# A two-layer hybrid decoder step: gate tiles two per ring slot, parameters begun under the first norm, page loads shared between two queues

## The diff under test

- **Gate tiles.** Two gate tiles share a ring slot (4 loads of 512 KB), and all four are issued before any page.
- **Pages.** Index pages half 1 go to another place and follow half 0 at once. Value pages stay on the sync queue (half 0 after the state mixer, half 1 after the first index score). Key pages, both halves, are loaded by GpSimd's queue, after its load of `y`.
- **Parameters.** Chunk 1 of layer 0 is loaded first of all and begun before the first norm, whose waiting time takes one more stage (`meanwhile`). Chunk 2 is computed right behind it, before VectorE's first scores, with transposes and taps after `w_in(3)` and `w_in(4)`. `choose(3)` then comes before the scans in both layers. Each chunk has its own parameter tile, and ScalarE copies the C part out. Both spills stand ahead of the loop over layers on GpSimd's queue.
- **Logits.** Block 2's logits lie in other places, so that two row groups wait only for the transposes of block 0. ScalarE does `exps(1)` before `y_evict(3)`.

```diff
-        Kd = [... ph[0:GC, 4096:...], cf[0:GC, 0:HG * 128] ...]
+        Kd = [... ph[0:GC, 4096:...], ph[0:GC, 2048:...], cf[0:GC, 0:HG * 128] ...]
+        pars = [t.rearrange("p (f e) -> p f e", e=HP) for t in (cut(HP * PAR_F), q[:, :, :].rearrange("p k t -> p (k t)")[:, 0:HP * PAR_F])]
+        Cc = cut(2 * HP * GC).rearrange("p (k e c) -> p k e c", k=2, e=HP)
...
+            if b == 2:
+                at = (0, 3072, 1024, 1792)[h % 4] + w * (h // 4)
+            else:
+                at = (1024 if b == 1 else 0) + w * h
# sync queue
-                for m in range(5):
-                    load(n + m, 512, io["w_glu_t"][l, GLU[m]])
+                for j in range(4):
+                    load(n + j, 1024, io["w_glu_t"][l, 2 * j:2 * j + 2].rearrange("m p c -> p m c"))
...
-                load_pages_x(l, 0, io["c_i"], pages_in[0])
+                load_pages_x(sp, l, 0, io["c_i"], pages_in[0])
+                sp.wait_ge(spill_bt, 32 * (2 * l + 2))
+                sp.wait_ge(spill_cp, 64 * (2 * l + 2))
+                sp.wait_ge(spill_e, 96 * (2 * l + 2))
+                sp.wait_ge(spill_tp, 32 * (2 * l + 2))
+                load_pages(sp, l, 1, pgI, io["c_i"], pages_in[1])
                 sp.wait_ge(core_done, 4 * l + 4)
                 sp.wait_ge(y_mm, 4 * l + 4)
-                load_pages(l, 1, pgI, io["c_i"], pages_in[1])
-                load_pages(l, 0, pgK, io["c_k"], pages_k[0])
-                load_pages(l, 0, pgV, io["c_v"], pages_v[0])
-                sp.wait_ge(si_mm, 2 * l + 2)
-                load_pages_x(l, 1, io["c_k"], pages_k[1])
-                load_pages(l, 1, pgI, io["c_v"], pages_v[1])
-                for m in range(5, 8):
-                    load(n + m, 512, io["w_glu_t"][l, GLU[m]])
+                load_pages(sp, l, 0, pgV, io["c_v"], pages_v[0])
+                sp.wait_ge(si_mm, 2 * l + 1)
+                load_pages_x(sp, l, 1, io["c_v"], pages_v[1])
# GpSimd queue
+            pool.dma_start(pars[0]..., io["ssm_t"][0, 0]).then_inc(par_in, 16)
             pool.wait_ge(x_in[KC // 2 - 2], 32)
...
-            pool.dma_start(ph[:, par_at:par_at + HP * PAR_F], io["ssm_t"][0, 0]).then_inc(par_in, 16)
+            pool.wait_ge(par_in, 16)
+            pool.dma_start(pars[1]..., io["ssm_t"][0, 1]).then_inc(par_in, 16)
             pool.wait_ge(f_ready, 1)
             pool.dma_start(fdram.ap(), frow[0:NH, :]...).then_inc(f_out, 16)
...
             spill(0, 0)
+            spill(0, 1)
+            pool.wait_ge(f_out, 16)
+            pool.wait_ge(spill_e, 96 * 2)
+            pool.dma_start(rbias[:, :, :], bass.AP(fdram, ...)).then_inc(rbias_in, 16)
...
             pool.dma_start(cat[:, 0:4, :], ydram.ap()...).then_inc(y_in, 16)
+            for r in range(2):
+                load_pages(pool, l, r, pgK[r], io["c_k"], pages_k[r])
# TensorE, layer 0
                 w_in(1)
                     tables()
-                w_in(2)
                     b_transposes(1)
-                w_in(3)
+                w_in(2)
                     kernel_taps(1, 2)
+                w_in(3)
+                    pe.wait_ge(kd_ready, 1)
+                    b_transposes(2)
                 w_in(4)
+                    pe.wait_ge(bt_ready, 2)
+                    kernel_taps(2, 2)
                 w_in(5)
# ScalarE
+            step_exp(1)
+            radius(1)
+            angle(1)
+            layer_norm(0)
...
                 y_evict(2)
                 pt_copies(0)
+                exps(1)
                 y_evict(3)
                 mixed_out(0)
-                exps(1)
# VectorE
+            early = params(1)
+            next(early)
+            next(early)
+            layer_norm(0, lambda: next(early))
...
+            for _ in early:
+                pass
+            for _ in params(2):
+                pass
...
+                        if b == 2 and t in (0, 2):
+                            dve.wait_ge(pt_mm, 20 * l + (2 if t == 0 else 6))
...
                 choose(2)
-                if l:
-                    choose(3)
+                choose(3)
                 scan(0)
                 scan(1)
```

More of the change, by code:

```diff
@@ L371, in bc, with load_pages, load_pages_x @@
             return t.to_broadcast(shape)
+        def load_pages(q_, l, r, dst, src, done):
+            with q_.Fori(0, 16) as i:
+                pg = q_.value_load(ptab[0:1, bass.ds(i + 16 * r, 1)], min_val=0, max_val=NPOOL - 1)
+                q_.dma_start(dst[:, bass.ds(i, 1), :], src[l, bass.ds(pg, 1), :, :].rearrange("o p c -> p o c")).then_inc(done, 16)
+        def load_pages_x(q_, l, r, src, done):
+            with q_.Fori(0, 4) as k:
+                for i in range(4):
+                    pg = q_.value_load(ptab[0:1, bass.ds(k * 4 + (16 * r + i), 1)], min_val=0, max_val=NPOOL - 1)
+                    q_.dma_start(acc[:, bass.ds(k + 4, 1), PAGE * i:PAGE * i + PAGE],
+                                 src[l, bass.ds(pg, 1), :, :].rearrange("o p c -> p o c")).then_inc(done, 16)
         block = ctx.enter_context(nc.Block())
@@ L385, in load @@
                     sp.wait_ge(jobs_begun, n - RING + 2)
[L386 to L398, removed]
+                dst = ring[:, n % RING, 0:cols]
+                if len(src.shape) == 3:
+                    dst = dst.rearrange("p (m c) -> p m c", m=src.shape[1])
+                sp.dma_start(dst, src).then_inc(w_loaded[n % RING], 16)
             for l in range(L):
@@ L959, in _ @@
                         pe.wait_ge(pt_ready, npt + 12)
-                    job(n + m, GLU_PAIR[m], 128, range(4), lambda kc: u[:, kc, :])
-                n += 8
+                    s, slot = GLU_PAIR[m], (n + m // 2) % RING
+                    begin(s)
+                    if m % 2 == 0:
+                        pe.wait_ge(w_loaded[slot], 16 * ((n + m // 2) // RING + 1))
+                    at = 512 * (1 - m % 2)
+                    product(s, lambda kc: ring[:, slot, at + 128 * kc:at + 128 * kc + 128], range(4), lambda kc: u[:, kc, :], T // 2,
+                            note=jobs_begun if m % 2 == 0 else None)
+                n += 4
                 all_empty()
@@ L1248, in w_in @@
                     m, s = W_IN[i], i % 2
+                    if l == 0 and i == 11:
+                        act.wait_ge(e_ready, 2)
                     if l and m == 12:
@@ L1311, in _ @@
                     relus(b, 24 * l + 8 * (b - 1))
[L1312 to L1325 removed]
+                for i in range(6, 13):
+                    w_in(i)
                 w_in(13)
@@ L1671, in params @@
                     dve.wait_ge(spill_bt, 32 * (v - 1))
-                powers([BP[:, k] for k in range(2)], Bb, CH)
+                powers([BP[:, k] for k in range(2)], Bb, CH, parts=(0,))
+                yield
+                powers([BP[:, k] for k in range(2)], Bb, CH, parts=(1,))
                 V.memset(m8x[:, 0:1], 0.0).then_inc(bp_ready, 1)
@@ L1676, in params @@
                     dve.wait_ge(spill_cp, 64 * (v - 1))
-                powers([CP[:, k] for k in range(2)], [pB[:, 2], pB[:, 3]], CH + 1, negate_im=True)
+                powers([CP[:, k] for k in range(2)], [Cc[:, 0], Cc[:, 1]], CH + 1, negate_im=True)
                 V.memset(m8x[:, 0:1], 0.0).then_inc(cp_ready, 1)
@@ L1700, in params @@
                 V.memset(m8x[:, 0:1], 0.0).then_inc(e_ready, 1)
-            for _ in params(1):
+            early = params(1)
+            next(early)
+            next(early)
+            layer_norm(0, lambda: next(early))
+            dve.wait_ge(consts_in, 80)
+            dve.wait_ge(rel_in, 32)
+            V.tensor_tensor(reltk, reltk, cst[:, C_MT:C_MT + 128], ALU.mult).then_inc(tk_ready, 1)
+            V.tensor_copy(hide[:, 0:128], cst[:, C_CM:C_CM + 128])
+            V.tensor_scalar(negid[:, :], ident, NEG, None, ALU.mult).then_inc(hide_ready, 1)
+            for _ in early:
+                pass
+            for _ in params(2):
                 pass
```

154 lines of the change are left out of this document (64 added, 90 removed).

## The program it belongs to

```python
u, q, k, v, q_idx, k_idx, w_idx = split_columns(x @ w_in)
ssm_out, h_re, h_im = s5_mixer(u, h0_re, h0_im, *ssm_params)
attn_out = attend(q, k, v, q_idx, w_idx, k_idx)
mixed = concatenate([ssm_out, attn_out]) @ w_out
x = layer_norm(ALPHA * x + mixed, ln1_g, ln1_b)
ple = sigmoid(x @ ple_w_gate) * (p @ ple_w_proj)
x = layer_norm(ALPHA * x + channel_mixer(x) + ple, ln2_g, ln2_b)
```

## The kernel as it stood

| | |
|---|---|
| median of 3 runs | 2377.7 us (2374.53 to 2385.37) |
| profiled execution | 2380.44 us, its span 2378.9 us |
| PE, PEld busy | 2076.4 us (87%), 1764.7 us (74%) |
| DVE, ACT, POOL busy | 700.3 us (29%), 410.7 us (17%), 186.3 us (8%) |
| mean granted TensorE clock | 0.919 of full speed |
| mixer of layer 0 up to `w_out` | 0 to 417 us |
| mixer of layer 1 up to `w_out` | 1088 to 1438 us |

### Its profile

The page is one execution under the profiler, slowest core; times in us unless marked ns, Lnnn a source line. Parts: engine busy times, 40 slices in busy tenths (PEclk is TensorE's granted clock), DMA queues, the critical chain, the costliest instruction groups (busy, mean ns, idle before and its releaser), DMA issues.

```text
span 2378.9 us, 29851 instructions
## 1 busy us (share of the span) xinstructions
PE 2076.4 (87%) x11240; PEld 1764.7 (74%) x11244; DVE 700.3 (29%) x1885; ACT 410.7 (17%) x823; POOL 186.3 (8%) x298
## 2 busy tenths in 40 slices
PE   7994735989999999998996449799999999999993
PEld 6783423868888888887773337688999999999982
DVE  5789450131330134012783501321000000000005
ACT  4420521021000000004214301211101101101112
POOL 1251100100002000200022000010000000000100
PEclk9996777989999999999977769799999999999995
DMA  4694212512225122513153122044576676667742
GB/s 145 137 236 150 69 47 72 201 42 68 71 78 159 60 71 74 149 59 114 67 110 89 45 79 72 20 147 149 195 251 208 213 233 219 213 218 235 243 151 84
DMA packets 107867, 311.60 MB, mean 131 GB/s; under 512 B 14592, under 2 KB 39904, under 8 KB 106560
## 3 DMA queue, kind: packets, MB, share of 16 engines
q1 hardware_dynamic: 84528, 229.00, 29.2%
q0 software_dynamic: 23248, 81.37, 12.4%
HBM read 264.22 MB, written 43.73 MB: 129 GB/s over the span
## 4 chain that ended last, share of the span: by engine, by line
PE 74%; DVE 8%; SPq 7%; issue 5%; DMA 2%; ACT 2%; POOL 0%; POOLq 0%; DVEq 0%; ACTq 0%
PE pair L677 37%; PE pair L1142 27%; PE pair L699 3%; SPq L391 2%; SPq L390 2%; DMA phase<-ssm_t 2%; PE pair L1097 1%; DVE acc L1591 1%; PE pair L827 1%; PE pair L823 1%; DVE phase L1590 1%; ACT x_res L1210 1%; SPq L389 1%; DVE kin L1561 1%; PE pair L1134 1%
## 5 line engine op out<-in xcount | busy, mean ns | idle before, releaser
L677 PE MATMUL pair<-x_res,ring 128*128 128x272 f32 (+2 forms) x2816 | 658.4, 396 | 22.5 <-ACT x_res L1210 19.7
L1142 PE MATMUL pair<-phase,ring 128*128 128x176 f32 x4224 | 635.0, 313 | 8.6 <-DVE phase L2015 7.7
L677 PEld LDWEIGHTS pair<-x_res,ring 128*128 128x128 f32 x2816 | 539.1, 192 | 136.9 <-issue 24.4
L1142 PEld LDWEIGHTS pair<-phase,ring 128*128 128x128 f32 x4224 | 631.8, 191 | 10.7 <-issue 10.6
L677 PE MATMUL pair<-phase,ring 128*128 128x272 f32 x832 | 193.8, 393 | 0.0
L677 PEld LDWEIGHTS pair<-phase,ring 128*128 128x128 f32 x832 | 158.3, 190 | 32.5 <-issue 0.4
L677 PE MATMUL pair<-acc,ring 128*128 128x272 f32 x256 | 64.3, 415 | 116.3 <-DMA ring<-w_glu_t 116.3
L2015 DVE TENSOR_TENSOR phase<-sg,pair 128x176 f32<-128x176 f32 x88 | 29.7, 338 | 437.3 <-ACT sg L1509 437.3
L677 PEld LDWEIGHTS pair<-acc,ring 128*128 128x128 f32 x256 | 51.5, 203 | 128.4 <-issue 117.1
L677 PE MATMUL pair<-cat,ring 128*128 128x272 f32 x512 | 119.6, 397 | 2.4 <-ACT cat L1435 2.4
L677 PEld LDWEIGHTS pair<-cat,ring 128*128 128x128 f32 x512 | 98.5, 193 | 23.1 <-ACT cat L1435 2.8
(11 more groups left out here) (388 smaller groups left out, 1799.0 us busy)
## 6 DMA issues: line engine op xcount, KB each, us to landing
ring<-w_gu_t SPq DMA_DIRECT2D x220, 512.0 KB, 4.0
ring<-w_dn_t SPq DMA_DIRECT2D x80, 704.0 KB, 4.2
ring<-w_in_t SPq DMA_DIRECT2D x28, 512.0 KB, 3.9
phase<-s_scratch POOLq DMA_DIRECT2D x8, 1444.0 KB, 7.5
ring<-w_ple_t SPq DMA_DIRECT2D x16, 640.0 KB, 3.9
s_scratch<-phase POOLq DMA_DIRECT2D x16, 512.0 KB, 5.8
ring<-w_out_t SPq DMA_DIRECT2D x16, 512.0 KB, 5.4
gathered_x<-phase POOLq DMA_DIRECT2D x12, 512.0 KB, 11.0
```

The costliest lines, as they stand in the source:

```text
L677: last = mm(pair[s][0:rows, 512 * half:512 * half + b - a], w(kc), rhs(kc)[:, a:b], start=(i == 0), stop=(i == len(kcs) - 1))
L1142: last = mm(pair[s][:, 512 * j:512 * j + CAP], w[:, 128 * kc:128 * kc + 128], src[:, kc, :], start=(kc == 0), stop=(kc == kn_ - 1))
```

## Forecast, written ahead of the run

TensorE's idle waits were taken to bound the kernel, the longest 116.3 us for gate tiles. From 2380.4 us, - 117.1 - 13.7 + 13.0 + 2.5 = -115.3 gave 2265.1; 2264 was predicted, range 2238 to 2303.

## Measured

Run time went down by 5.1%.

| | before | changed | predicted |
|---|---|---|---|
| median, 4 runs each on one chip | 2379.4 us | 2258.78 us (2257.25 to 2259.75) | 2264 (2238 to 2303) |
| span of the profiled execution | 2378.9 us | 2258.1 us | |

The ratio of the times is 0.9491, 95% interval 0.9468 to 0.9515. Three groups of rows of the changed kernel answer to the earlier trace rows. In its numbering every product with a weight tile is line 686, B transposes are 744, index scores 790, selected logits 983; the edits of the experiments shift such numbers by up to two lines.

The account below looks back on a forecast made before the run.

Parts of the forecast that it names:

- Gate tiles: Both layers, gate products to selected logits: issuing all tiles before pages ends TensorE's wait, gaining 59.3 + 57.8 = 117.1 us.
- Key pages at nothing: Key-page loads on GpSimd's queue: 1.65 us a page taken, under the 1.97 us available, so no cost.
- Index pages and exponentials: Index scores to gate products: earlier index pages (some 9.6 us) and block 1 exponentials (some 4.1) gain 13.7 in layer 1.
- The new places of block 2's logits: Two row groups freed early; the releases TensorE waits for came in time already, so costed at nothing.
- Parameters first: Layer 0: VectorE waits for B spills behind the bias-table write; gate products start at 313.8 instead of 300.79, losing 13.0 us.
- The restart: Layer 0, kernel taps to index scores: 3.0 us added for TensorE's slow restart after its long wait.
- The head: Start of the kernel: two parameter stages before the first norm's subtraction delay all by 1.2 to 5.7 us, 2.5 taken.
- Rivals: Pages late 0.22, no stall for the spills 0.08, slower than before 0.03, another load taking the gate tiles' place 0.05.
- No spill stall: Layer 0: VectorE goes on at about 75 instead of 111, gate products some 30 us sooner, 2235 us; chance 0.08.

Follow-up runs that it names:

- e1: Kernel before with only the gate tiles two to a ring slot and issued before any page, page loops unmoved: 2309.8 us, ratio 0.9714.
- e4: Changed kernel with both key-page loops back on the sync queue, in front of the value pages: 2271.9 us, ratio 0.9555.
- e5: Changed kernel with sixteen more page loads per layer on GpSimd's queue, the first key half being loaded twice: 2293.7 us in one run.
- e11: Changed kernel with block 1's exponentials back behind the eviction of the last state product and block 0's mixed values: 2262.7 us, ratio 0.9505.
- e6: Changed kernel with the first norm ahead of all parameter work on VectorE and ScalarE, parameter load still first on GpSimd's queue: 2255.4 us in one run.
- e7: Changed kernel with the bias-table write made from 128 partitions instead of 8, in its place before the B spills: 2216.7 us, ratio 0.9301.
- e9: Changed kernel with the bias-table write made from 16 partitions instead of 8, in its place before the B spills: 2232.0 us, ratio 0.9384.
- e10: Kernel before with only the bias-table write made from 128 partitions: 2377.7 us, ratio 0.9999.
- e3: Changed kernel with the bias-table write still on GpSimd's queue but issued behind the first chunk's spills: 2243.8 us, ratio 0.9444.

## Looking back

### Why the prediction was right, point by point

- **Gate tiles, -117.1.** As read from the joint kernel the term is right: 92.3 and 90.8 us became 32.5 and 32.5, together -118.1 (the prediction's own rows, 331.81 + 2 x 0.75 - 300.79, give 32.5; its 33.0 has half a microsecond that no row shows). As a statement on that part alone it was wrong; e1 shows -65. The step "gate tiles before the pages ... this wait goes. What is late next is the selection" passed over the two page loops that the sync queue reached only at 331.57 and 352.00. The final sum holds because the pages move in the same change.
- **Key pages at nothing.** Estimated 1.65 us a page, measured 1.52 to 1.53 (up to 1.60 in the second half of layer 1). No wait for them. The queue is worth 13 us (e4), and the room behind the last page is 7 to 9 us (e5), so 0.2 to 0.3 us a page would have used it up. The Trainium skill ("SBUF — State Buffer", section "SBUF: two separate sides") warns that VectorE, while it runs an operation in a two-port mode, can hold up the descriptors of DMAs from GpSimd; these 0.07 us a page, while VectorE ran its maxima, are the most that the trace leaves for it.
- **Index pages and exponentials, -13.7 in layer 1.** Measured from index scores to gate products: 183.7 became 166.6, so -17.1. e11 gives the exponentials 7.8 in this layer (6.0 in layer 0) where the sum had 4.1, which covers the difference; the 9.3 left are the index pages' 9.6. The new places of block 2's logits were costed at nothing, and no run takes them out.
- **Parameters first, +13.0.** Each link was there: B spills held, VectorE free at 111.6 (110.8 predicted), the mark at 118.9 (118.1), TensorE idle 44.5 (46), index scores at 143.6 (143.8, or 146.3 with the head), then 168.5 us to the gate products (170.0). The restart cost less than its 3.0: 24.5 us from the transposes to the index scores, where the rows at full clock sum to 22.7. Less the head this makes 312.08 - 300.79 - 3.4 = +7.9, so 5.1 less than the term.
- **The head, +2.5.** Measured +3.4, inside the range of 1.2 to 5.7, but by luck. The prediction has VectorE's two stages end after `x` is ready; in the trace VectorE stood idle for 0.89 us before its first subtraction, and by e6 the stages cost at most 0.7. The rest stays without them, most likely the load beside `x`, which the term does not hold.
- **Sum.** Output product of layer 0: +11.3 before the gate products, -59.8 to the selected logits, +3.9 behind them (matmuls there ran at the lower clock: 8 products of line 986 took 1.94 us, as at that place in layer 1, where before the first 8 took 1.07), together -44.6. By layer 1's output product -119.0, where the prediction has -115.3. Behind that product another 1.8 us fall away, so the spans differ by 120.8. The misses are small, and the largest, 5.1 and 3.4 us too little gained, are partly made up by the 3.9 us behind the logits, which no term holds.
- **Rivals.** None came true. "No spill stall", at 2235, is where this kernel can be brought: a quick table write gives it, and more (2216.7). Its condition, a table write quicker than the earlier trace rows show, is what e7 makes true.

The mechanism on which the whole of layer 0 turned, a slow table write in front of the spills, was shown by making the write quick (e7), by halving its time (e9) and by its costing nothing where nobody waits (e10).

### What to carry to other kernels

When a wait is taken away, price the part alone and together with the others: what is issued behind the removed wait may be the next thing late, and the gain then belongs to the combination. A transfer that was slow and free becomes a stall as soon as work behind it is wanted earlier, so look at landings, not only at waits, on each queue past which a step is moved. Moving the slow transfer moved about half of what it saved to another stall (e3); making it quick ended the wait for it (e7).

### What the runs showed of the hardware that was not expected

- The same 2560 KB, written with the same row length, landed in 55.4 us from 8 partitions, 29.5 from 16 and 10.3 from 128. With 16 partitions the queue held 96.8% of the DMA engines' time at 99 GB/s, so busy engines were not a full rate.
- A slow DMA on another queue still goes with late neighbours: with the table on the sync queue one B spill landed in 4.6 us and the other in 33.8; with no table in front the median was 3.8.
- With a load of 332 KB beside the inputs, the median landing of the pieces of `x` was 6.1 us instead of 4.3.
- After 44.5 us idle TensorE's granted clock was 0.50 of full speed, the lower of its levels (1.2 of 2.4 GHz): 16 transposes took 3.64 us where they take 1.91 at full clock. A wait of 7.1 us (e7) had the same effect on them, 3.63 us, and the way from there to the index scores took 24.1 us against 24.5. So the long wait cost its length and hardly more at the restart than a short one.
